# Moving the issue of the decay-row loads from SyncE to ScalarE in the backward pass of a hybrid encoder block

### Which function is being tuned?

```python
# per direction, chunks of 128 positions, 16 heads
a_cs = jnp.cumsum(jnp.moveaxis(da, 2, -1), axis=-1)          # (b,c,g,r,l)
lower = jnp.tril(jnp.ones((SSD_CHUNK, SSD_CHUNK), dtype=bool))
seg = a_cs[..., :, None] - a_cs[..., None, :]                  # (b,c,g,r,l,s)
decay_in = jnp.exp(jnp.where(lower, seg, -jnp.inf))
scores = jnp.einsum('bclgn,bcsgn->bcgls', cc, bc)
y_diag = jnp.einsum('bcgls,bcgrls,bcsgrp->bclgrp', scores, decay_in, xr)
```

### What does the change do?

Each quarter of the next slot's rows is now issued by ScalarE, directly behind its two exponentials of the same quarter of the old slot; the first slot's four quarters are issued by ScalarE too, at step 1. The waits of the load stay the same, its size and its place too. SyncE no longer issues any of them.

```diff
--- before.py
+++ after.py
@@ -622,11 +622,26 @@
                     e.wait_ge(v_g, 2 * (i - 1) + q // 2 + 1)
                 o = Ef[i % 2] if d == 0 else Eb
                 e.activation(out=o[:, q * 4:(q + 1) * 4, :].rearrange("p h l -> p (h l)"), in_=bk(2 + d), func=AF.Exp).then_inc(a_E, 1)
+            if i < LB:
+                rrload(i + 1, q)
+
+        def rrload(i, k):
+            n, c = i // 4, LB - i
+            if i > 0:
+                e.wait_ge(p_E, 8 * (i - 1) + 2 * k + 2)
+            elif k == 0:
+                e.wait_ge(d_sel, 64)
+            e.wait_ge(d_cs, 16 * (n + 1))
+            e.dma_start(out=RR[48:51, :, k * 512:(k + 1) * 512],
+                        in_=cs_d[c].rearrange("(d a h) l -> a d (h l)", d=2, a=3)[:, :, k * 512:(k + 1) * 512]).then_inc(d_RR[k], 16)
 
         for p in range(NT + 2):
             n = p - 2
             for s in range(4):
                 i = 4 * n + s
+                if p == 1 and s == 1:
+                    for k in range(4):
+                        rrload(0, k)
                 if n >= 0:
                     e.wait_ge(p_bs, i + 1)
                     if i >= 2:
@@ -1016,16 +1031,6 @@
                 q.wait_ge(v_jb, L + 1)
                 q.dma_start(out=modr_d[j[1]:j[1] + 1, :], in_=acc[0:1, :]).then_inc(d_modr, 16)
 
-        def rrload(i, k):
-            n, c = i // 4, LB - i
-            if i > 0:
-                q.wait_ge(p_E, 8 * (i - 1) + 2 * k + 2)
-            elif k == 0:
-                q.wait_ge(d_sel, 64)
-            q.wait_ge(d_cs, 16 * (n + 1))
-            q.dma_start(out=RR[48:51, :, k * 512:(k + 1) * 512],
-                        in_=cs_d[c].rearrange("(d a h) l -> a d (h l)", d=2, a=3)[:, :, k * 512:(k + 1) * 512]).then_inc(d_RR[k], 16)
-
         def y_store(i):
             c = LB - i
             q.wait_ge(v_y, i + 1)
@@ -1040,9 +1045,6 @@
                     for k in range(4):
                         c_ = 4 * (NT - 1 - p) + k
                         q.dma_start(out=hT_d[c_].rearrange("p (k l) -> p k l", k=8), in_=hT[p % 2][:, :, k * 128:(k + 1) * 128]).then_inc(d_hT[p % 2], 16)
-                if s == 1 and p == 1:
-                    for k in range(4):
-                        rrload(0, k)
                 if s == 0 and p == 0:
                     q.wait_ge(p_md, 1)
                     for k in range(4):
@@ -1054,30 +1056,20 @@
                     if s == 0:
                         q.wait_ge(a_cv, 12 * n + 12)
                     q.dma_start(out=C_d[c].rearrange("p (g l) -> p g l", g=2), in_=pre[n % 3][:, 10:12, sl_of(s)]).then_inc(d_C[n % 2], 16)
-                    if i < LB:
-                        rrload(i + 1, 0)
                     q.wait_ge(a_sc, i + 1)
                     q.dma_start(out=B_d[c], in_=Bt[i % 2][:]).then_inc(d_B[i % 2], 16)
                     q.wait_ge(v_xs, i + 1)
                     q.dma_start(out=xs_d[c], in_=flat(xs[i % 2])).then_inc(d_xs[i % 2], 16)
                     if i > 0:
                         y_store(i - 1)
-                    if i < LB:
-                        rrload(i + 1, 1)
                 if s == 0 and (p - 1, 8) in STEPS:
                     after_job((p - 1, 8))
-                if n >= 0 and i < LB:
-                    rrload(i + 1, 2)
                 if (p, s) in STEPS:
                     after_job((p, s))
-                if n >= 0 and i < LB and s < 3:
-                    rrload(i + 1, 3)
                 sp_forward_early(q, p, s)
             if p < NT:
                 q.wait_ge(v_ct, p + 1)
                 q.dma_start(out=cs_d[4 * (NT - 1 - p):4 * (NT - p)].rearrange("c p l -> p c l"), in_=csT[0:96]).then_inc(d_cs, 16)
-            if n >= 0 and 4 * n + 3 < LB:
-                rrload(4 * n + 4, 3)
             for k in (4, 5):
                 if (p, k) in STEPS:
                     after_job((p, k))
```

### What does the profiler show before the change?

The page is one execution under the profiler, slowest core; times in us unless marked ns, Lnnn a source line. Parts: engine busy times, 40 slices in busy tenths (PEclk is TensorE's granted clock), DMA queues, the critical chain, the costliest instruction groups (busy, mean ns, idle before and its releaser), DMA issues.

```text
span 2147.2 us, 35207 instructions; the slowest of 8 cores (2104.5 to 2147.2 us)
## 1 busy us (share of the span) xinstructions
PE 1576.3 (73%) x10244; PEld 824.1 (38%) x10244; DVE 1383.2 (64%) x2154; ACT 1029.6 (48%) x1673; POOL 418.0 (19%) x616
## 2 busy tenths in 40 slices
PE   0768979788875699998999999995158788798000
PEld 0434545444433344444444444442124344344000
DVE  4337778777856467778777777768624344344798
ACT  5357767766654355555465555552023233233221
POOL 0000000000001011121112111110144444454552
PEclk9798999999976799999999999997579899899655
DMA  8887887766689657756665676551187767666598
GB/s 236 188 156 189 218 223 208 182 165 179 155 209 195 183 145 167 162 141 144 157 168 138 155 164 155 128 123 60 54 283 242 245 232 256 226 214 201 181 313 308
DMA packets 189324, 399.97 MB, mean 186 GB/s; under 512 B 75473, under 2 KB 91857, under 8 KB 183651
## 3 DMA queue, kind: packets, MB, share of 16 engines
q1 hardware_dynamic: 142388, 250.44, 36.0%
q0 software_dynamic: 46752, 147.28, 32.2%
HBM read 452.26 MB, written 166.21 MB: 288 GB/s over the span
## 4 chain that ended last, share of the span: by engine, by line
PE 38%; DVE 19%; DMA 18%; issue 12%; SPq 4%; POOL 4%; ACT 4%; DVEq 1%; POOLq 0%; ACTq 0%
DMA wt<-wc_s,IDXW 10%; PE PS L1123 9%; PE PS L1217 8%; PE PS L1788 5%; PE PS L355 3%; DMA RR<-cs_s 2%; PE PS L1806 2%; PE PS L371 2%; SPq L1042 2%; DMA adab<-w_ada 2%; DMA jb<-w_ada 2%; DVE xc L1902 1%; DVE cyf L1438 1%; DVE xc L1914 1%; PE PS L1140 1%
## 5 line engine op out<-in xcount | busy, mean ns | idle before, releaser
L1123 PE MATMUL PS<-wz,hTc 128*128 128x512 bf16 x1536 | 364.8, 380 | 13.9 <-DVE rsw L1312 11.2
L1788 PE MATMUL PS<-wt,hsT 128*128 128x512 bf16 x760 | 200.5, 411 | 83.5 <-DMA wt<-wc_s,IDXW 83.5
L1123 PEld LDWEIGHTS PS<-wz,hTc 128*128 128x128 bf16 x1536 | 148.7, 98 | 191.0 <-issue 20.0
L355 PE MATMUL PS<-hT,winx 128*128 128x512 bf16 x768 | 193.2, 400 | 12.6 <-ACT pre L605 7.9
L1820 ACT ACTIVATE hsT<-PS 128x1024 bf16<-128x1024 bf16 x95 | 97.2, 1023 | 152.6 <-PE PS L1779 151.5
L1842 DVE TENSOR_TENSOR yst<-PS,gate_bc 128x1024 bf16<-128x1024 f32 x95 | 116.2, 1225 | 65.8 <-PE PS L1806 55.9
L1834 DVE COPY aT<-PS 128x256 bf16<-128x256 bf16 x95 | 27.7, 292 | 181.0 <-PE PS L1797 170.3
L1881 POOL DMA_INDIRECT wt<-wc_s,IDXW x95 | 95.0, 1000 | 221.8 <-PE PS L1779 165.7
L1788 PEld LDWEIGHTS PS<-wt,hsT 128*128 128x128 bf16 x760 | 73.5, 103 | 167.3 <-issue 108.4
L1533 POOL TENSOR_SCALAR RS<-ST 128x1 f32<-128x1 f32 x32 | 13.5, 423 | 635.7 <-ACT junk L1287 635.7
L387 PE MATMUL PS<-RR,gT 116*128 116x256 bf16 x512 | 92.7, 297 | 52.1 <-DMA RR<-cs_s 34.6
(11 more groups left out here) (301 smaller groups left out, 3402.6 us busy)
## 6 DMA issues: line engine op xcount, KB each, us to landing
wc_s<-w13p POOLq DMA_DIRECT2D x64, 512.0 KB, 9.5
ys_s<-yst SPq DMA_DIRECT2D x95, 256.0 KB
xin<-x SPq DMA_DIRECT2D x32, 512.0 KB, 7.4
jb<-w_ada SPq DMA_DIRECT2D x32, 512.0 KB, 4.8
y_s<-yt SPq DMA_DIRECT2D x32, 512.0 KB
wc_s<-w2p POOLq DMA_DIRECT2D x32, 512.0 KB, 8.4
yv<-y_s SPq DMA_DIRECT2D x32, 512.0 KB, 12.0
xr<-x SPq DMA_DIRECT2D x32, 512.0 KB, 6.4
```

Of the source, the lines that this page charges most:

```text
L355: ins = e.matmul(bk(j % 2), lhsT=winx[:, k, j * 128:(j + 1) * 128], rhs=hT[p % 2][:, k, :], start=(k == 0), stop=(k == 7))
L1123: e.matmul(bk(b + n), lhsT=hTc[c % 3][:, k, :], rhs=wz[:, k, c0:c0 + 512], start=(k == 0), stop=False)
L1788: ins = e.matmul(bk(2 + j % 2), lhsT=hsT[j % 3][:, k, :], rhs=wt[j % NSTR][:, k * 512:(k + 1) * 512], start=(k == 0), stop=(k == 7))
```

### What were the times without the change?

| | |
|---|---|
| median of 3 runs | 2165.61 us (2152.7 to 2168.28) |
| the profiled execution | 2148.76 us, its slowest core's span 2147.2 us |
| PE, DVE, ACT, POOL busy | 73%, 64%, 48%, 19% |
| granted TensorE clock, core 0 | 0.885 |
| backward pass in the trace | about 168 to 690 us |

### What happened to the run time?

The kernel now needs 1.1% less time.

The changed kernel takes 2138.28 us (median of 10 runs) against 2164.66 us for the kernel before (10 runs). The ratio is 0.9887, with a 95% interval of 0.9860 to 0.9914: 24.5 us less, 18.6 to 30.3.

A forecast was written before the change was run, and what follows sets the result against it. The prediction took TensorE to set the pace in the middle of the backward pass, with waits for rows as the reachable cost. Its terms, 20 + 5 - 8 = 17 us less than 2165.6, gave 2149 us, range 2122 to 2173.

The forecast's parts named there:

- Full tiles: Backward pass outside the last slots: 20 of 23 us of TensorE's row waits removed, 8 us of ScalarE issue time added.
- Last slots: Last eight slots of the backward pass, DMA engines already 95% busy: 5 of 11.8 us of row waits removed.
- Cost on ScalarE: Row issues in the full tiles: a third of 25 us of ScalarE time, 8 us, falls on the path.
- The other side: ScalarE's issues held up in every slot, 1 us mean for 96: 64 us cost against 25 won; slower by over 1%: 0.14.

### Why the forecast of 2149 us held, and which of its terms were off

The kernel became 24.5 us faster where 17 were forecast, 2138 us in a range of 2122 to 2173. At 1.1% that is just over the line of 1%, where the forecast had put a chance of 0.36; it gave 0.50 to less than 1% either way. The near hit of the sum is in part luck: in the full tiles two errors of the forecast cancelled. The main cause of the gain is that the 6 KB row loads left SyncE's queue, where they were issued behind, and landed behind, its bulk stores. TensorE's wait for them fell from 34.6 us on the slowest core (29.8 to 43.6 on the eight) to 1.1 us. The slots of the backward pass (a slot is one chunk of 128 tokens, with its rows loaded in four quarters; the last eight slots have no projection) became 23.8 us shorter (510.4 to 486.6 us, mean of 8 cores).

- **Full tiles: 20 us less and 8 us of cost forecast, 12 us net; 13.0 us net measured** (416.7 to 403.7 us). The net figure agrees by luck, as the gain was put too high and the cost too high. TensorE's wait for rows went from 23.3 to 0.1 us (mean of 8 cores), more than the 20 us that the forecast took, but waits of TensorE for tiles of VectorE grew in its place, from 0.7 to 8.0 us for yt (the scan's output) and from 14.6 to 17.8 us for Ef (the decays); the forecast had no term for that. The place was right: slots 8 and 12, at the starts of two full tiles, fell from 17.5 and 17.7 us to 10.7. The mechanism was only half told. It is true that SyncE, held in issuing the four stores of hT at the start of a tile, issued these rows 14.0 us late. But with one hT store per slot behind the rows, still on SyncE, the rows were issued 1.3 us after their place was free and then landed 11.7 us later, and the two slots took 13.1 and 14.6 us. A held issue and a late landing are two faces of the same backlog in one queue; a queue of its own removes both (0.3 us to issue, 5.7 to landing). Part of what was won in slot 8 returned in the next one, which grew from 14.5 to 16.3 us: there VectorE now waits for the y store, which still stands behind the hT stores (12.9 us in three waits on the slowest core, 7.9 us as the mean of 8; none before).
- **Last slots: 5 us less forecast, 10.8 us measured** (93.7 to 82.9 us). This is the term that was most off. The forecast held that with the DMA engines 95% busy a late row stays late, and that the weights for the forward pass set the end. Yet the rows were late only in SyncE's queue: on ScalarE's 90% of the first quarters landed within 6.4 us, not 12.9, though the DMA engines moved as much (busy share 0.89 and 249 GB/s, against 0.95 and 217 before, slowest cores). TensorE's wait for rows there went from 11.2 to 0.2 us (mean of 8 cores), where the forecast counted 5 of 11.8. With all quarters issued first in each slot but on SyncE the last slots took 92.6 us; with quarter 1 issued 2 us later but on ScalarE they took 85.9. So about 3 us of the 10.8 belong to the moment of issue and most of the rest to the queue. What must arrive before the forward pass took back only a little: the way from slot 31 to it grew by 2.3 us. With these weight loads moved to ScalarE's queue and the rows left on SyncE, the last slots took 95.8 us, so the weights were not the backlog; that leaves the y and xs stores as the likely one, which was not tried by itself. One share could not be separated: as TensorE's idle time there fell from 31.9 to 26.4 us, its granted clock rose from 0.78 to 0.87 and its busy time fell from 61.8 to 56.7 us (means of 8 cores). The 11.0 us less wait for rows are as large as the whole gain, but 5.5 us of other idle time came in their place, and 5.1 us less busy time made up for it.
- **Cost on ScalarE: 8 us forecast, about 1.6 us by an estimate from a run.** The issue time was right (0.240 us each), the third of it on the path was not. With two more issues behind each row load ScalarE's sequencer had 127.5 us more to do, and the full tiles grew by 9.3 us, 7%. That includes the added traffic. If that share holds for them too, the 92 row issues of these slots cost 1.6 us. The trace shows why: the issue runs beside ScalarE's arithmetic. Timeline of the changed kernel (start, us):

```profile
303.50 0.63 ACT L624 ACTIVATE Ef<-PS 128x512 bf16<-128x512 f32 x1
...
303.86 0.24 ACTq L635 DMA_DIRECT2D RR<-cs_s  x1
...
303.98 0.64 ACT L624 ACTIVATE Eb<-PS 128x512 bf16<-128x512 f32 x1
...
582.40 1.28 ACT L624 ACT_TABLE_LOAD   x1 [4.12 <-PE PS L387]
583.04 0.24 ACTq L635 DMA_DIRECT2D RR<-cs_s  x1
583.70 0.60 ACT L624 ACTIVATE Ef<-PS 128x512 bf16<-128x512 f32 x1
```

  The issue at 303.86 lies within the exponential that runs to 304.13, the one at 583.04 within a table load that runs to 583.68. The engine does not stop for them. The issue does not wait for the exponentials that stand before it in the program either: the one at 583.04 goes out ahead of the exponential at 583.70.
- **The other side, 2205 us, if ScalarE's issues were held up as SyncE's are, did not come.** The longest took 1.312 us, while SyncE sat for 9.79 us in one hT store from 299.64 on; ScalarE's issue at 303.86 fell into that time and took 0.24 us. So what held SyncE was not something that ScalarE's issue needs too. With one hT store per slot instead, no such issue took over 1.25 us in the slots of the slowest core, so in these slots the hold came with the four of them in a row. The Trainium skill (Perfetto Trace Analysis, DMA Instruction, HWDGE) says that the descriptor generator is locked for exclusive use while an instruction's descriptors are made. A lock held for these 9.79 us would have held ScalarE too, and this trace does not agree with that reading.

The Trainium skill (DMA: Bandwidth & Descriptors, Queues, rings and completion order) says that SyncE and ScalarE each have a row of rings on the same 16 DMA engines, and that an engine takes turns between rows packet by packet. The landing times of the first quarters in the last slots agree: 12.9 us at the 90th percentile on SyncE's queue, 6.4 on ScalarE's. The Trainium skill (DMA: Bandwidth & Descriptors, Issuing engines are not separate DMA queues) also says that issuing from several engines saves only the sequencer's time. Here the measurement differs: prompt issue on SyncE left the last slots at 92.6 us and the queue of its own brought 82.9.

### What carries over to other kernels?

A small load that a matmul waits for is better off in a queue without bulk transfers: look in the chain of waits both for the issue time of the stores ahead of it and for its own landing, as curing only the first turns it into the second. When an engine's issues run beside its own arithmetic in the timeline, their cost is not their duration; measure it by adding more of them. And look at what stays behind in the old queue: here the y store took over part of the wait. Spreading a burst of bulk stores is the other way, worth as much in the full tiles here (404.6 us against 403.7), and was not tried together with the change.

### What did the runs show of the hardware?

- A transfer of 6 KB from DRAM to SBUF cost ScalarE 0.240 us to issue, one of 6 KB from DRAM to DRAM 0.693 us.
- ScalarE's issue overlapped its own activations and a table load, and went out 0.66 us ahead of an exponential that stands before it in the program; 127.5 us more of issues, with their traffic, cost 9.3 us.
- SyncE was held up to 9.79 us in the issue of one 256 KB store, while another engine's issues went through in 0.24 us.
- Rows of 6 KB in a queue of their own landed within 7.9 us (quarter 0, last slots), in a queue shared with bulk stores within 15.1 us, at a busy share of the DMA engines of 0.89 and 0.95.
